# Second-layer expert weights landed one expert ahead, with a GpSimd copy to the place that TensorE reads

### What does this kernel compute?

```python
def expert_block(args):                      # rows of one expert
    rows, e = args
    xb = xt[rows]
    hb = xb @ w1[e] + b1[e]                  # w1[e]: 1024 x 2048, 8.39 MB
    g, u = hb[:, :D_EXPERT], hb[:, D_EXPERT:]
    g = jnp.minimum(g, SWIGLU_LIMIT)
    u = jnp.clip(u, -SWIGLU_LIMIT, SWIGLU_LIMIT)
    glu = g * jax.nn.sigmoid(g * SWIGLU_ALPHA)
    return ((u + 1.0) * glu) @ w2[e] + b2[e] # w2[e]: 1024 x 1024, 4.19 MB
...
out = jnp.zeros((N, D), y.dtype).at[row_tok].add(y * row_w[:, None].astype(y.dtype))
```

### What does the change do?

There is a second place for one expert's `w2` (`w2_ahead`, four quarters). Expert 0's `w2` still lands where TensorE reads, and so does that of the last expert; those of experts 1 to 30 land in the second place, issued one expert ahead, before the next expert's `w1`. GpSimd waits for the landing and for TensorE's use of the quarter before, and copies each quarter over. The second place lies over the constants of the next layer and the bias vectors; so the bias rows are stored to HBM, and the store awaited, ahead of the first such load, and the constants (`const_b`, the gate bias) are fetched behind the last expert's weights. VectorE adds the constant to the bias tiles after four more jobs than before.

```diff
@@ -340,6 +340,7 @@
         hiddenT_ov = xgT_ov.rearrange("p (a b) -> p a b", b=P)
 
 
+        w2_ahead = [arena.view(arena.at + 2048 * j, 2048) for j in range(KD // 2)]
         vectors_at = at_gate + 12288 - 784
         assert arena.at <= vectors_at
         arena.at = vectors_at
@@ -667,6 +668,7 @@
 
         w1_in = {k: sem(f"w1_rows{P * k}_in") for k in range(0, KD, 2)}
         w2_in = {k: sem(f"w2_rows{P * k}_in") for k in range(0, KD, 2)}
+        w2_ahead_in = [sem(f"w2_ahead_rows{2 * P * j}_in") for j in range(KD // 2)]
         b1_in = sem("expert_b1_in")
         w1_used, w2_used = sem("w1_chunks_used"), sem("w2_chunks_used")
         select_ready, gathered, info_done, spread_ready = sem("select_ready"), sem("gathered"), sem("slot_info_done"), sem("spread_ready")
@@ -801,16 +803,14 @@
                 if q == q_o[0]:
 
                     sp.wait_ge(job_done, first_branch + 1)
-                    sp.dma_start(cb, a["const_b"]).then_inc(consts_b_in, 16)
                     sp.dma_start(rel_bias[0:32], a["rel_bias_2"]).then_inc(bias_vectors_in, 16)
                     sp.dma_start(rel_onehot[0:32], a["onehot"]).then_inc(bias_vectors_in, 16)
-                    sp.dma_start(gate_b[0:1], a["odd_gate_b_2"]).then_inc(consts_b_in, 16)
 
             def expert_rows(name, e, j):
                 which = slice(e, e + 1) if isinstance(e, int) else bass.ds(e, 1)
                 return a[name][0, which, 2 * P * j:2 * P * j + 2 * P, :].rearrange("o (p s) n -> (o p) (s n)", s=2)
 
-            def load_expert(e, wait_pair, wait_output):
+            def load_first(e, wait_pair):
 
                 which = slice(e, e + 1) if isinstance(e, int) else bass.ds(e, 1)
                 for n, k in enumerate(W1_ORDER):
@@ -822,26 +822,42 @@
                                      a["exp_b1"][0, which, :].rearrange("o (g r n) -> (o r) g n", g=2, r=4))\
                           .then_inc(b1_in, 16)
                     sp.dma_start(w1_pair[k // 2], expert_rows("exp_w1", e, k // 2)).then_inc(w1_in[k], 16)
-                for j in range(KD // 2):
-                    wait_output(2 * j + 1)
-                    sp.dma_start(w2_pair[j], expert_rows("exp_w2", e, j)).then_inc(w2_in[2 * j], 16)
 
             def panels_left(n):
 
                 sp.wait_ge(job_done, (last_branch if n < 4 else n_jobs - 3 if n < 6 else n_jobs - 1) + 1)
 
-            def gates_left(k):
-                if k == 1:
-                    empty(sp, last_branch)
-
-            load_expert(0, panels_left, gates_left)
             def wait_used(count_, value):
                 sp.wait_ge(count_, value)
                 sp.nop(nofuse=True)
 
-            with sp.Fori(1, N_EXP) as e:
-                load_expert(e, lambda n: wait_used(w1_used, e * KD + (n + 1 - KD)),
-                            lambda k: wait_used(w2_used, e * KD + (k + 1 - KD)))
+            load_first(0, panels_left)
+            empty(sp, last_branch)
+            for j in range(KD // 2):
+                sp.dma_start(w2_pair[j], expert_rows("exp_w2", 0, j)).then_inc(w2_in[2 * j], 16)
+
+            empty(sp, n_jobs - 1)
+            sp.wait_ge(bias_row_ready, 1)
+            sp.dma_start(scratch, bias_row[0:8, :].rearrange("p (o n) -> p o n", o=1).to_broadcast([8, P, 384]))\
+              .then_inc(bias_stored, 16)
+            sp.wait_ge(bias_stored, 16)
+            for j in range(KD // 2):
+                sp.dma_start(w2_ahead[j], expert_rows("exp_w2", 1, j)).then_inc(w2_ahead_in[j], 16)
+
+            with sp.Fori(1, N_EXP - 2) as e:
+                load_first(e, lambda n: wait_used(w1_used, e * KD + (n + 1 - KD)))
+                for j in range(KD // 2):
+                    wait_used(w2_in[2 * j], e * 16 + 16)
+                    sp.dma_start(w2_ahead[j], expert_rows("exp_w2", e + 1, j)).then_inc(w2_ahead_in[j], 16)
+            for e in (N_EXP - 2, N_EXP - 1):
+                load_first(e, lambda n: sp.wait_ge(w1_used, (e - 1) * KD + n + 1))
+            for j in range(KD // 2):
+                sp.wait_ge(w2_used, (N_EXP - 2) * KD + 2 * j + 2)
+                sp.dma_start(w2_pair[j], expert_rows("exp_w2", N_EXP - 1, j)).then_inc(w2_in[2 * j], 16)
+            for j in range(KD // 2):
+                sp.wait_ge(w2_in[2 * j], 16 * (N_EXP - 1))
+            sp.dma_start(cb, a["const_b"]).then_inc(consts_b_in, 16)
+            sp.dma_start(gate_b[0:1], a["odd_gate_b_2"]).then_inc(consts_b_in, 16)
 
             def load_panel(q):
                 pl = panels[q]
@@ -891,11 +907,6 @@
 
             for q in range(n_panels, n_panels + 4):
                 load_panel(q)
-
-            sp.wait_ge(bias_row_ready, 1)
-            sp.dma_start(scratch, bias_row[0:8, :].rearrange("p (o n) -> p o n", o=1).to_broadcast([8, P, 384]))\
-              .then_inc(bias_stored, 16)
-            sp.wait_ge(bias_stored, 16)
 
             sp.wait_ge(moe_out_ready, 2)
             for lo, n, base in ((0, P, T - 1), (P, T, P - 1)):
@@ -926,6 +937,17 @@
                 sp.dma_start(out[0, P * i:P * i + P, :], z[:, i, :]).then_inc(stored, 16)
             sp.wait_ge(stored, 32)
 
+
+        @block.gpsimd
+        def _(pool):
+
+            with pool.Fori(1, N_EXP - 1) as e:
+                for j in range(KD // 2):
+                    pool.wait_ge(w2_ahead_in[j], e * 16)
+                    pool.nop(nofuse=True)
+                    pool.wait_ge(w2_used, e * KD + (2 * j + 2 - KD))
+                    pool.nop(nofuse=True)
+                    pool.tensor_copy(w2_pair[j], w2_ahead[j]).then_inc(w2_in[2 * j], 16)
 
         @block.scalar
         def _(act):
@@ -2578,12 +2600,12 @@
             for n in range(n_jobs, n_jobs + 4):
                 empty_job(n)
 
+            for n in range(n_jobs + 4, first_even):
+                empty_job(n)
             dve.wait_ge(bias_in_b, 32)
             dve.wait_ge(consts_b_in, 32)
             chained(dve.tensor_tensor(toep, toep, cbc("log_mult").rearrange("p (o n) -> p o n", o=1)
                                       .to_broadcast([P, 8, 384]), ALU.add))
-            for n in range(n_jobs + 4, first_even):
-                empty_job(n)
             for s in range(n_units, len(units) + 2):
                 if s < len(units):
                     row_max(s)
```

### Where does the old version spend its time?

How to read it: one execution, slowest core, us unless ns; L and a number is a source line. 1 busy time by engine, 2 the same in 40 slices (tenths; PEclk the granted TensorE clock), 3 DMA queues, 4 the chain that set the end, 5 groups by cost and what they waited for, 6 DMA issues and landing times.

```text
span 2196.4 us, 28763 instructions
## 1 busy us (share of the span) xinstructions
PE 1958.0 (89%) x10888; PEld 1119.9 (51%) x10889; DVE 710.4 (32%) x1548; ACT 449.6 (20%) x876; POOL 0.2 (0%) x4
## 2 busy tenths in 40 slices
PE   6999998987899888777777998899999999999997
PEld 3767767521233222212221332376499976648996
DVE  2223223321111111111111112214267744426776
ACT  1322230100001000000000001112245431014543
POOL 0000000000000000000000000000000000000000
PEclk8999999988999999988998999999999999999999
DMA  9244563689989999999999989953166644433662
GB/s 355 95 155 190 211 193 115 248 348 425 425 355 372 426 425 425 426 426 426 426 425 425 424 327 426 345 161 106 41 200 189 183 124 135 134 106 101 186 177 82
DMA packets 189151, 590.97 MB, mean 269 GB/s; under 512 B 10571, under 2 KB 110722, under 8 KB 153124
## 3 DMA queue, kind: packets, MB, share of 16 engines
q1 hardware_dynamic: 187068, 587.68, 70.9%
q10 hardware_dynamic: 2024, 2.46, 0.4%
HBM read 587.48 MB, written 2.62 MB: 269 GB/s over the span
## 4 chain that ended last, share of the span: by engine, by line
PE 65%; DMA 28%; DVE 3%; ACT 2%; issue 1%; SPq 0%; ACTq 0%; DVEq 0%
DMA lower<-in_exp_w 27%; PE psum L2014 12%; PE psum L1417 8%; PE psum L1769 6%; PE psum L2026 5%; PE psum L1519 5%; PE psum L1524 5%; PE psum L1781 3%; PE psum L1809 3%; PE psum L1551 3%; PE psum L1498 2%; PE psum L1504 1%; PE psum L1425 1%; DMA lower<-in_mod_w 1%; PE psum L1843 1%
## 5 line engine op out<-in xcount | busy, mean ns | idle before, releaser
L1781 PE MATMUL psum<-lower,upper 128*32 128x512 f32 x1152 | 179.6, 748 | 102.7 <-DMA lower<-in_exp_w 96.1
L1769 PE MATMUL psum<-lower,upper 128*64 128x512 f32 x1024 | 236.9, 612 | 34.8 <-DMA lower<-in_exp_w 34.8
L2014 PEld LDWEIGHTS psum<-rounded 128*128 128x128 f32 x2112 | 258.6, 189 | 3.4
L2014 PE MATMUL psum<-rounded 128*128 128x256 f32 x2112 | 260.1, 283 | 0.0
L2482 DVE TENSOR_SCALAR upper<-psum 128x512 f32<-128x512 f32 x34 | 23.6, 693 | 652.8 <-PE psum L1781 352.6
L1769 PEld LDWEIGHTS psum<-lower,upper 128*64 128x64 f32 x1024 | 70.7, 138 | 199.6 <-issue 137.4
L1417 PE MATMUL psum<-upper,lower 128*128 128x256 f32 (+1 forms) x880 | 167.0, 391 | 4.1 <-ACT upper L974 4.1
L1781 PEld LDWEIGHTS psum<-lower,upper 128*32 128x32 f32 x1152 | 33.8, 123 | 241.5 <-DMA lower<-in_exp_w 125.2
L1417 PEld LDWEIGHTS psum<-upper,lower 128*128 128x128 f32 (+1 forms) x880 | 129.8, 174 | 37.2 <-issue 12.7
L1174 ACT ACTIVATE upper<-upper 128x512 f32<-128x512 f32 x32 | 20.2, 632 | 547.2 <-DVE upper L2482 547.2
L2026 PE MATMUL psum<-rounded 128*128 128x512 f32 x528 | 128.8, 392 | 2.4 <-DVE rounded L2681 2.4
(11 more groups left out here) (387 smaller groups left out, 1930.3 us busy)
## 6 DMA issues: line engine op xcount, KB each, us to landing
lower<-in_exp_w SPq DMA_DIRECT2D x128, 2048.0 KB, 25.3
upper<-in_exp_w SPq DMA_DIRECT2D x128, 1024.0 KB, 22.4
lower<-in_ffn_w_up SPq DMA_DIRECT2D x88, 512.0 KB, 5.4
lower<-in_mod_w SPq DMA_DIRECT2D x12, 2048.0 KB, 10.4
lower<-in_w_in SPq DMA_DIRECT2D x12, 2048.0 KB, 9.1
lower<-in_ffn_w_down SPq DMA_DIRECT2D x44, 512.0 KB, 5.8
lower<-in_odd_w_in SPq DMA_DIRECT2D x8, 2048.0 KB, 11.1
lower<-in_even_w_in SPq DMA_DIRECT2D x7, 2048.0 KB, 15.5
```

Of the source, the lines that this page charges most:

```text
L1769: ins = pe.matmul(bank[first_bank + r % 2][64 * half:64 * half + 64].rearrange("p (g n) -> p g n", g=2), rows, gate_and_up(k, r), start=Fa ...
L1781: ins = pe.matmul(bank[4][32 * r:32 * r + 32].rearrange("p (g n) -> p g n", g=2), rows, gate_and_up(k, r), start=first, stop=last, tile_po ...
L2014: ins = pe.matmul(bank[4 + b][:, T * g:T * g + T], w[:, g, k, :], x[:, k, :], start=(k == m == 0), stop=(k == KD - 1 and m == 2))
```

### How fast was the old version?

| | |
|---|---|
| time, median of 3 runs | 2197.1 us (2196.28 to 2197.66) |
| the profiled execution: its time / its span | 2198.22 us / 2196.4 us |
| TensorE busy | 1958.0 us (89%) |
| VectorE / ScalarE / GpSimd busy | 710.4 (32%) / 449.6 (20%) / 0.2 us (0%) |
| HBM read / written | 587.48 / 2.62 MB |
| chain that ended last | TensorE 65%, DMA 28% of the span, of that DMA of expert weights 27% |

### What did the forecast say?

The prediction took transfers to bound the expert stage, with the DMA full at 429 GB/s. Weights 20 us late, less 4 made up by TensorE, less 10 from the last expert, gave +6 us: 2203 us, range 2192 to 2212.

### Did it help?

Change in run time: +0.66%.

The kernel with the change took 2211.44 us (median of 4 runs, 2211.02 to 2216.8) against 2197.38 us before: a ratio of 1.0066 (95% interval 1.0052 to 1.0079), 14.1 us slower. The profiled execution is the one of 2216.8 us (span 2215.0).

The account below looks back on a forecast made before the run.

Parts of the forecast that it names:

- 32 us for the store: Before the first expert: storing 1.57 MB of bias rows at 49 GB/s takes some 32 us, ending near 457 us.
- a stream 10 us late: Start of the expert stage: prefetch starts near 459 us, after the gap has gone, so the weight stream is 10 us late.
- 20 us late: Expert 1: its first-layer weights, behind 4.19 MB more in a stream 10 us late, come 20 us late.
- 4 that TensorE makes up: Expert stage: TensorE makes up some 4 us in stretches that it bounds itself, read from the row around 582 us.
- 9.8 that the last expert gives back: Last expert: its first-layer weights no longer stand behind second-layer ones, which gives 9.8 us back.
- the other side: Before the first expert: store takes about 16 us, prefetch fits the gap, stream starts 6 us earlier, time near 2191 us.
- The copies fit, as assumed: Expert stage: copies on an idle GpSimd assumed to fit within the 29.3 us that 12.58 MB take per expert.
- Taking the store away behind the experts gained nothing: Behind the experts: removing the store there gains nothing, as TensorE is busy.

### Why the kernel became slower, and where the forecast held

**The main cause is the awaited store of the bias rows ahead of the first prefetch.** The second place for `w2` lies over the bias vectors, so the queue first stores them and waits: 34.42 us for 1.57 MB, from 421.5 to 455.9 us, in the only stretch in which the prefetch could have been free; the stream of weights, which started near 449 us before, starts at 457.5. With that store alone moved early in the kernel before, it took 2208.92 us instead of 2197.47; with that store alone moved back behind the experts in the changed kernel, it took 2191.92 us instead of 2211.44. The forecast had this mechanism and its size nearly right (32 us for the store, a stream 10 us late): it took the rate from the quiet stretch behind the experts (49 GB/s, an end near 457 us).

**The direction held, and the range by only 0.6 us (2211.44 of 2212); the size came out at +14 us where +6 was named.** The forecast's sum was 20 us late, less 4 that TensorE makes up, less 9.8 that the last expert gives back. Its three terms, as one execution of each kernel shows them:

- *The first-layer weights come 20 us late.* Measured 17.5 us at expert 2, whose last pair was worked on at 518.64 us instead of 501.13: the stream started some 8.5 us later (457.5 against 449) instead of 10, and up to 9.8 us are the second-layer weights that now stand ahead. The bias rows were ready 2.45 us earlier in this execution than in that of before (420.88 against 423.33 us); counted from there the lateness is 20.0 us, as forecast.
- *TensorE makes up some 4 us in the stretches that it bounds itself.* This step was wrong: the lateness was 17.5 us at expert 2 and 18.0 us at expert 30, through both experts with two passes. In the first of those stretches, in both kernels, TensorE's chain ran from one expert into the next without a wait for weights, for 141.4 us before (560.25 to 701.63) and 141.8 after (577.80 to 719.58). The transfers do have slack there: the DMA's busy share falls to 0.68 and 0.76 in the two 20 us windows from 640 to 680 us before, and to 0.56 and 0.84 from 660 to 700 after. But TensorE entered the stretch 17.5 us late and had no wait for weights in it that could shrink. The forecast took a chain without waits for slack; it is the opposite.
- *The last expert gives 9.8 us back.* The mechanism held, the size didn't: 18.0 - 11.85 = 6.2 us. The weights come earlier, but the last expert then waits for TensorE: its products could start only at 1389.08, after expert 30's activation, the gathering of the last expert's own rows and expert 30's second-layer sums, and 13.91 us of them follow without a wait. If only the weights had bound it, its last pair would have begun at 1387.47 + 18.0 - 9.8 = 1395.7 and ended 3.66 us later, at 1399.3; it ended at 1402.98. In the kernel with the store moved back the same step gave 7.5 us; the 1.3 us between the two are expert 30's last 16 products just before, 3.25 us in the one execution and 1.92 in the other.

So 17.5 + 0.5 - 6.2 = 11.8 us in the expert stage, where the forecast's terms give 6.2: the second and third were wrong the same way, by 8.1 us, and the first takes 2.5 back. Some 2 us more came right behind it: the products that keep TensorE busy before the next layer took 9.33 us instead of 7.67, at a granted clock of 0.83 instead of 0.91 in their 20 us windows; with the store moved back alone they took 7.95 us, and with the store alone moved early 7.98, so most of that part may belong to this one execution. By 1570 us the changed kernel is 14.0 us behind, as timed; the profiled execution, at 2216.8 us the longest of four, lost 4.6 us more in later layers that the change doesn't touch, and the other three runs, at 2211.0 to 2211.9 us, don't show that. Single executions also reach the experts 2 to 4 us apart, so these terms are good to a few us. A check from the times: the store alone costs 11.5 us; with up to 9.8 for the second-layer weights in front, and 6.2 to 7.5 that the last expert gives back, that makes at most 13.8 to 15.1 us, against 14.1 measured. The 9.8 has no run of its own.

**The 2191 us that the forecast named for the other side came by another way.** It gave that time to a store of half the length, with a stream that starts 6 us earlier. With the store moved back the kernel took 2191.92 us, but the stream started no earlier: the prefetch was in by 440 us and the DMA then stood idle until TensorE had used expert 0's weights. The gain came in the last expert. A shorter store was not run.

**The prefetch by itself didn't shorten the stage that the transfers bound.** The bytes are the same and the queue is full either way. Issuing second-layer weights one expert ahead moves 4.19 MB into idle time once, at the start, and the worth of it appears once, at the end, where the last expert's weights come earlier. With the start undisturbed (store moved back) that was 5.5 us of the time (3 to 8 by the interval), not 9.8 (4.19 MB at 429 GB/s).

**The copies fit, as assumed.** Each took 1.893 us, 7.6 us per expert out of about 29.6, and the kernel with all of them but the store moved back was faster than before. From the first experts with two passes to the second, 17 experts took 504.5 us without copies (723.58 to 1228.06) and 504.6 with them (741.58 to 1246.19). VectorE's busy time rose by 119 us and cost nothing that can be seen: the operations that grew build the next expert's selection, which is not in the chain of waits.

**Taking the store away behind the experts gained nothing, as forecast.** Behind the experts TensorE's chain from the next layer's first products to its first mixing products takes 133.4 us before (1423.03 to 1556.47) and 133.9 us after (1436.52 to 1570.46), although VectorE no longer waits 32.7 us there for the bias tiles.

### What carries over to other kernels?

Before a prefetch is moved into a gap, price what has to leave the place first, at the rate that the trace shows for that very transfer: here storing 1.57 MB took 34.4 us, three and a half times what the 4.19 MB of the prefetch need. A chain that shows no waits for data is not slack: a delay that entered it here at expert 2 was still there at expert 30. And the full queue gained from looking further ahead only what moved into its idle time, paid out where the queue ends, as far as TensorE didn't bind there.

### What did the hardware show that was not expected?

The store of 8 partitions, each repeated 128 times, moved 49 GB/s at a busy share of 0.44, on an otherwise idle queue (430 to 450 us, kernel after) as well as behind the panels (1420 to 1440 us, kernel before); the weights ran at 420 to 430 GB/s. The Trainium skill, "DMA: Bandwidth & Descriptors", section "Why a DMA increments its semaphore by 16 and not by 1", says that a transfer uses the largest number of engines up to 16 that divides the slowest dimension of both its sides, which by the code is 8 for this store. The busy share of just under a half agrees; no run here stored with another outer dimension.

VectorE's small operations on SBUF waited for whole GpSimd copies. Lines of VectorE from 440 to 1400 us, before (busy us, mean ns):

```profile
L2470 DVE TENSOR_SCALAR upper<-lower,upper 128x32 f32<-128x32 f32 x128 | 21.8, 239 | 0.0
...
L2466 DVE COPY upper<-upper 128x4 f32 x32 | 5.5, 172 | 55.6 <-issue 55.6
```

The same lines after:

```profile
L2492 DVE TENSOR_SCALAR upper<-lower,upper 128x32 f32<-128x32 f32 x128 | 104.6, 884 | 0.0
L2488 DVE COPY upper<-upper 128x4 f32 x32 | 34.7, 1085 | 57.3 <-issue 57.3
```

And one such stretch of the kernel after in its timeline (start us, us, engine, instruction):

```profile
528.66 5.57 POOL L950 COPY upper<-upper 128x2048 f32<-128x2048 f32 x3 [23.74 <-PE psum L1853]
528.68 1.89 DVE L2488 COPY upper<-upper 128x4 f32 x1 [0.76 <-issue]
530.48 3.78 DVE L2492 TENSOR_SCALAR upper<-lower,upper 128x32 f32<-128x32 f32 x2
```

A copy of 4 columns takes 1.89 us, the length of one GpSimd copy, and two operations of 32 columns take 3.78, the length of two. The tensor_scalar operations of the experts with two passes grew too (128x64 from 253 to 1585 ns, 128x256 from 414 to 2078). The four operations of 128x512 in an activation stayed at 682 to 694 ns, but none of them ran while GpSimd copied, so they say nothing on the contention; a copy of 128x2 from PSUM, which did in two cases, stayed at 161 ns. The Trainium skill, "SBUF — State Buffer", section "Who interferes with whom", says that VectorE's copies and tensor_scalar operations can run in a mode that takes the pair of ports shared with GpSimd, that whichever issues first has the pair for its whole instruction, and that the other blocks; these durations agree.
